# Cache pages with four rows to a partition, the column of ones as a product, and index keys loaded earlier, in a hybrid decoder layer with PEER experts

**Trace summary.** One profiled execution on the slowest core, in us unless ns is written; L12 is line 12 of the kernel. 1 busy time (PEld: TensorE's weight loads), 2 busy tenths in 40 slices (PEclk: granted clock), 3 DMA queues, 4 the chain that ended last, 5 costly groups with the idle time before them and its releaser, 6 DMA issues.

```text
span 2588.1 us, 32331 instructions
## 1 busy us (share of the span) xinstructions
PE 1944.7 (75%) x10217; PEld 1453.1 (56%) x10217; DVE 1542.3 (60%) x3422; ACT 1100.4 (43%) x1712; POOL 1313.1 (51%) x1156
## 2 busy tenths in 40 slices
PE   4887699965888757977868868767776887686666
PEld 2444466733566446756655755545564776564455
DVE  0434457378678743457788598999563465356441
ACT  1222333303545534544544555544453554344435
POOL 0000000027757844555677577766564566467775
PEclk9989665987988967877977977968888998785657
DMA  6000300129989978899899799989898999988998
GB/s 207 10 5 5 84 1 1 66 98 376 352 300 370 319 243 294 287 335 328 304 352 352 254 336 357 336 301 356 297 331 289 316 350 332 363 320 325 374 360 307
DMA packets 281545, 685.28 MB, mean 265 GB/s; under 512 B 69729, under 2 KB 122338, under 8 KB 281378
## 3 DMA queue, kind: packets, MB, share of 16 engines
q0 software_dynamic: 165888, 604.05, 64.3%
q1 hardware_dynamic: 110386, 69.76, 9.1%
q10 hardware_dynamic: 5104, 9.45, 1.1%
HBM read 679.38 MB, written 3.76 MB: 264 GB/s over the span
## 4 chain that ended last, share of the span: by engine, by line
PE 33%; POOL 17%; DVE 15%; issue 14%; DMA 7%; SPq 6%; ACT 4%; DVEq 2%; ACTq 1%; another core or an unknown queue 1%; POOLq 0%
POOL region L542 17%; PE ps L1810 6%; DVE region L1371 5%; DMA region<-in_peer_v,region 4%; PE ps L1400 3%; SPq L427 3%; PE ps L1560 3%; DVE region L1278 2%; PE ps L1623 2%; SPq L431 2%; PE ps L1520 2%; DVE stat L1275 2%; DMA region<-in_peer_u,region 2%; PE ps L1492 2%; PE ps L1501 2%
## 5 line engine op out<-in xcount | busy, mean ns | idle before, releaser
L542 POOL DMA_INDIRECT region<-in_peer_u,region x576 | 658.6, 1143 | 793.0 <-PE ps L1520 561.7
L1810 PE MATMUL ps<-ident,region 128*128 128x128 f32 x4608 | 774.8, 325 | 354.3 <-ACT region L902 269.4
L902 ACT ACTIVATE region<-region 128x1024 f32<-128x1024 f32 x576 | 659.5, 1146 | 744.5 <-DMA region<-in_peer_v,region 713.5
L1371 DVE SCALAR_TENSOR_TENSOR region<-region 128x1024 f32<-128x1024 f32 x576 | 700.9, 1223 | 418.4 <-DMA region<-in_peer_u,region 375.9
L1810 PEld LDWEIGHTS ps<-ident,region 128*128 128x128 f32 x4608 | 639.9, 168 | 512.6 <-ACT region L902 306.6
L542 POOL DMA_INDIRECT region<-in_peer_v,region x576 | 654.3, 1136 | 466.4 <-PE ps L1810 292.8
L1623 PE MATMUL ps<-w_uk_s,region 128*128 128x512 f32 x544 | 275.1, 631 | 0.0
L1623 PEld LDWEIGHTS ps<-w_uk_s,region 128*128 128x128 f32 x544 | 100.2, 205 | 72.8 <-issue 72.8
L1400 PE MATMUL ps<-region 128*128 128x512 f32 (+1 forms) x320 | 128.3, 562 | 11.4 <-ACT region L575 11.4
L1400 PEld LDWEIGHTS ps<-region 128*128 128x128 f32 x320 | 63.4, 200 | 75.5 <-issue 62.3
L777 ACT ACTIVATE region<-ps 128x512 f32<-128x512 f32 x136 | 79.1, 581 | 45.8 <-PE ps L1623 38.7
(11 more groups left out here) (284 smaller groups left out, 2479.1 us busy)
## 6 DMA issues: line engine op xcount, KB each, us to landing
region<-in_cache_b_ckv SPq DMA_DIRECT2D x128, 128.0 KB
region<-in_w_peer_q SPq DMA_DIRECT2D x3, 4096.0 KB, 24.0
region<-in_peer_u,region POOLq DMA_INDIRECT x576
region<-in_peer_v,region POOLq DMA_INDIRECT x576
region<-in_cache_a_k SPq DMA_DIRECT2D x128, 64.0 KB
region<-in_cache_a_v SPq DMA_DIRECT2D x128, 64.0 KB
region<-in_w_in ACTq DMA_DIRECT2D x3, 2048.0 KB, 21.2
region<-in_w_out SPq DMA_DIRECT2D x4, 1024.0 KB
```

The costliest lines, as they stand in the source:

```text
L542: pool.indirect_dma_start(ring[:, r, :], None, a[table], bass.IndirectOffsetOnAxis(ap=experts[:, t, n:n + 1], axis=0)).then_inc(landed[r], 16)
L902: sc(ring[:, r, :], ring[:, r, :], ACT.Copy, scale=wts[:, t % 2, n:n + 1]).then_inc(S["scaled_row"], 1)
L1371: v.scalar_tensor_tensor(ring[:, r, :], ring[:, r, :], 1.0, hbuf[:, t % 2, :], ALU.mult, ALU.mult, accum_out=acts[:, t % 2, n:n + 1]).then ...
L1810: last = te.matmul(ps[6 + c // 4][:, (c % 4) * P:(c % 4 + 1) * P], ring[:, r, c * P:(c + 1) * P], ident[:], is_transpose=True, start=(n == ...
```

**Starting point.**

| what | value |
|---|---|
| time, median of 3 | 2599.91 us (2585.31 to 2600.45) |
| the profiled execution's own time | 2589.96 us |
| its span in the trace | 2588.1 us |
| busy: TensorE, VectorE, GpSimd, ScalarE | 1944.7, 1542.3, 1313.1, 1100.4 us |
| granted clock of TensorE, mean | 0.81 |
| DMA packets | 281545, of them 69729 under 512 B |

**Computes.**

```python
def index_scores(qi, wi, ki):                     # mixer A chooses 256 of 2056 keys
    s = relu(einsum('nqhd,nld->nqhl', qi, ki))
    return einsum('nqh,nqhl->nql', wi, s)
...
k_g, v_g = cache_a_k[phys, off], cache_a_v[phys, off]
out_a = attend_selected(qa, k_g, v_g, idx <= qpos[None, :, None])
...
def page_part(phys_pg):                           # mixer B, latent attention
    k, v = mla_keys(cache_b_ckv[phys_pg], cache_b_kpe[phys_pg], w_uk, w_uv, g_k_b)
    s = einsum('nqhd,nshd->nhqs', qb, k) * scale_b
    m = s.max(axis=-1); p = exp(s - m[..., None])
    return m, p.sum(axis=-1), einsum('nhqs,nshd->nhqd', p, v)
...
def peer_ffn(...):                                # per token: 8 heads x 16 experts
    act = gelu(einsum('td,thkd->thk', xb, peer_u[e]))
    return einsum('thk,thkd->td', g * act, peer_v[e])
```

**Patch.** A page's 128 rows go to 32 partitions, four consecutive rows to each, so a partition's part of a page is one contiguous piece four times as long; four pages share a block of four slots. The order of keys in the slots changes with it, and the index scores are put back in order when ScalarE copies them out. The column of ones leaves the buffers of values; a second product of the same weights with four columns of a constant tile gives the sum. The first two loads of index keys get their own part (idx_in), at step 106; the use begins at step 116. The key, value and weight buffers of mixer A begin behind w_peer_q, which therefore stays and is loaded twice, not three times; the second half of w_out is loaded once mixer A has ended. Mixer B takes 50 steps for a sequence, before 55, mixer A 15, before 12, and the other parts shift.

```diff
-        c_s = pages_of_c.view(NPG + 1, DC + 1)
+        c_s = pages_of_c.view(NPG + 1, DC)
...
-        w_out_1 = Region(X_END, KEPT_END).view(KD, SEQ)
+        w_out_1 = Region(KEPT_END - KD * SEQ, KEPT_END).view(KD, SEQ)
...
-        X = Region(0, X_END)
+        X = Region(KD * D, X_END)
         k_s = X.view(NPG + 1, P)
-        v_s = X.view(NPG + 1, P + 1)
+        v_s = X.view(NPG + 1, P)
...
-        C_PAGES = [(0, 6), (6, 12), (12, NPG + 1)]
-        chain_b = [(f"b{b}", 24 + 55 * b, 24 + 55 * (b + 1), MB) for b in range(NB)]
-        chain_a = [("c0b", 0, 56, MC), ("r1", 56, 66, MR), ("c1", 66, 116, MC), ("idx", 116, 164, 2 + NB * MI), ("rows", 164, 170, 6),
...
+        C_PAGES = [(0, 4), (4, 12), (12, NPG + 1)]
+        chain_b = [(f"b{b}", 24 + 50 * b, 24 + 50 * (b + 1), MB) for b in range(NB)]
+        chain_a = [("c0b", 0, 54, MC), ("r1", 54, 62, MR), ("c1", 62, 106, MC), ("idx_in", 106, 107, 2), ("idx", 116, 151, NB * MI), ("rows", 151, 155, 6),
+                   ("y0", 155, 158, 3), ("top0", 158, 174, 10), ("r2", 174, 184, MR), ("c2", 184, 228, MC), ("top1", 228, 260, 20),
+                   ("r3", 260, 268, MR), ("c3", 268, 310, MC), ("top2", 310, 352, 34), ("sel", 352, 355, 4), ("a_init", 355, 357, 2), ("y1", 357, 359, 3)]
+        at = 362
...
-            chain_a.append((f"a{b}", at, at + 12, MA))
-            at += 12
+            chain_a.append((f"a{b}", at, at + 15, MA))
+            at += 15
...
+            def load_page(b, g, buf, flat, s):
+
+                x, i = g // 4, g % 4
+                page = flat[ds(page_of(b, g), 1)].rearrange("a (p j) c -> (a p) j c", j=4)
+                sp.dma_start(buf[32 * i:32 * i + 32, 4 * x:4 * x + 4, :], page).then_inc(s, 16)
+
...
-                    sp.dma_start(buf[:, g, 0:w], flat[ds(page_of(b, g), 1)].rearrange("a p c -> (a p) c")).then_inc(s, 16)
+                    load_page(b, g, buf, flat, s)
...
+                    if q < 4:
+                        dst = i_row[0:NTOK, 4 * P * q:4 * P * q + 4 * P].rearrange("t (p j) -> t j p", j=4)
+                        src = ps[3 + 2 * (q % 2)][0:NTOK, :].rearrange("t (j p) -> t j p", j=4)
...
                 hold(sp, S["ao_kept"], NB)
-                load_w_pq()
+                load_w_out(w_out_1, SEQ, SEQ, S["w_out_s_in"])
...
-                        last = te.matmul(ps[4][0:NTOK, 0:DC + 1], s_s[:, g, :], c_s[:, g, :], start=(g == 0), stop=(g == NPG))
+                        te.matmul(ps[4][0:NTOK, 0:DC], s_s[:, g, :], c_s[:, g, :], start=(g == 0), stop=(g == NPG), skip_group_check=True)
+                        last = te.matmul(ps[4][0:NTOK, DC:DC + 4], s_s[:, g, :], ones[:, 0:4], start=False, stop=(g == NPG), skip_group_check=True)
...
-                    last = te.matmul(ps[3][0:NTOK, 0:P + 1], sa_s[:, g, :], v_s[:, g, :], start=(g == 0), stop=(g == NPG))
+                    te.matmul(ps[3][0:NTOK, 0:P], sa_s[:, g, :], v_s[:, g, :], start=(g == 0), stop=(g == NPG), skip_group_check=True)
+                    last = te.matmul(ps[3][0:NTOK, P:P + 4], sa_s[:, g, :], ones[:, 0:4], start=False, stop=(g == NPG), skip_group_check=True)
```

More of the change, by code:

```diff
@@ L183, in program @@
         a_m = late.view(NTOK)
+        q_blk = late.view(NTOK)
+        oa_s = late.view(P)
         pages_of_c = Region(OT_AT, HBUF_AT)
-        c_s = pages_of_c.view(NPG + 1, DC + 1)
+        c_s = pages_of_c.view(NPG + 1, DC)
         w_out_0 = Region(OT_AT, HBUF_AT).view(KD, SEQ)
-        X_END = 14480
+        X_END = 14720
         mixer = Region(X_END, KEPT_END)
@@ L221, in program @@
         i_all = X.view(NPG + 1, NTOK)
-        X = Region(0, X_END)
+        X = Region(KD * D, X_END)
         k_s = X.view(NPG + 1, P)
-        v_s = X.view(NPG + 1, P + 1)
+        v_s = X.view(NPG + 1, P)
         kT_s = X.view(2, 4, P)
         sa_s = X.view(NPG + 1, NTOK)
-        q_blk = X.view(NTOK)
-        oa_s = X.view(P)
         ps = [ctx.enter_context(nc.psum_tensor(f"ps{i}", [P, 512], F32)) for i in range(8)]
@@ L264, in program @@
             "idx_scored", "idx_relu", "idx_summed", "w_diag", "w_bcast", "compact", "uk_turned", "uk_ready", "q_lat", "qabs_ready",
-            "sk_in", "sk_turned", "skT_ready", "w_out_in", "g_ffn_in", "w_pq_in",
+            "sk_in", "sk_turned", "skT_ready", "w_out_in", "w_out_s_in", "g_ffn_in", "w_pq_in",
             "scored", "biased", "exped", "p_turned", "pT_ready", "attended", "normed_o", "o_turned", "oT_ready", "o_up", "mixed",
@@ L315, in program @@
         MA, MI, MR, MC = 22, 8, 19, 34
-        C_PAGES = [(0, 6), (6, 12), (12, NPG + 1)]
-        chain_b = [(f"b{b}", 24 + 55 * b, 24 + 55 * (b + 1), MB) for b in range(NB)]
-        chain_a = [("c0b", 0, 56, MC), ("r1", 56, 66, MR), ("c1", 66, 116, MC), ("idx", 116, 164, 2 + NB * MI), ("rows", 164, 170, 6),
-                   ("y0", 170, 173, 3), ("top0", 173, 188, 10), ("r2", 188, 196, MR), ("c2", 196, 246, MC), ("top1", 246, 260, 10),
-                   ("r3", 260, 268, MR), ("c3", 268, 312, MC), ("top2", 312, 370, 44), ("y1", 370, 372, 3), ("sel", 372, 376, 4), ("a_init", 376, 379, 2)]
-        at = 379
+        C_PAGES = [(0, 4), (4, 12), (12, NPG + 1)]
[4 more added lines that the diff above has]
+        at = 362
         for b in range(NB):
@@ L325, in program @@
                 at += 2
-            chain_a.append((f"a{b}", at, at + 12, MA))
-            at += 12
-        chain_a += [("lat", 478, 480, 2), ("mixS", 480, 484, 4), ("r4", 486, 496, MR), ("c4", 496, 511, MC), ("y3", 128 * 4 + LAG + 3, 128 * 4 + LAG + 6, 3)]
+            chain_a.append((f"a{b}", at, at + 15, MA))
+            at += 15
+        chain_a += [("lat", at, at + 1, 2), ("mixS", at + 2, at + 5, 4), ("r4", at + 5, at + 12, MR), ("c4", at + 12, at + 27, MC),
+                    ("y3", 128 * 4 + LAG + 3, 128 * 4 + LAG + 6, 3)]
         plan = [[] for _ in range(STEPS)]
@@ L406, in _, with load_w_out @@
             meet(sp, 1)
-            def load_w_out(dst, c0, w):
+            def load_w_out(dst, c0, w, s):
                 for k in range(KVA):
                     rows = a["w_out"][k * G * DH:(k + 1) * G * DH, c0:c0 + w].rearrange("(g d) n -> d g n", g=G)
-                    sp.dma_start(dst[k * DH:(k + 1) * DH, 0:G, :], rows).then_inc(S["w_out_in"], 16)
-                sp.dma_start(dst[:, G:, :], a["w_out"][HA * DH:, c0:c0 + w].rearrange("(c p) n -> p c n", p=P)).then_inc(S["w_out_in"], 16)
+                    sp.dma_start(dst[k * DH:(k + 1) * DH, 0:G, :], rows).then_inc(s, 16)
+                sp.dma_start(dst[:, G:, :], a["w_out"][HA * DH:, c0:c0 + w].rearrange("(c p) n -> p c n", p=P)).then_inc(s, 16)
             def load_w_pq():
@@ L417, in _ @@
             sp.dma_start(sk[:], a["peer_sub_keys"].rearrange("h p n d -> n (h p) d")).then_inc(S["sk_in"], 16)
-            load_w_out(w_out, 0, D)
+            load_w_out(w_out, 0, D, S["w_out_in"])
             sp.dma_start(g_ffn[:], row("g_norm_ffn", D)).then_inc(S["g_ffn_in"], 16)
@@ L427, in page_of, with load_pages @@
                 return sp.value_load(pages[0:1, b * NPG + g:b * NPG + g + 1], min_val=0, max_val=NPHYS - 1)
-            def load_pages(b, g0, g1, buf, w, flat, new, s):
+            def load_page(b, g, buf, flat, s):
+                x, i = g // 4, g % 4
+                page = flat[ds(page_of(b, g), 1)].rearrange("a (p j) c -> (a p) j c", j=4)
+                sp.dma_start(buf[32 * i:32 * i + 32, 4 * x:4 * x + 4, :], page).then_inc(s, 16)
+            def load_pages(b, g0, g1, buf, flat, new, s):
                 for g in range(g0, min(g1, NPG)):
-                    sp.dma_start(buf[:, g, 0:w], flat[ds(page_of(b, g), 1)].rearrange("a p c -> (a p) c")).then_inc(s, 16)
+                    load_page(b, g, buf, flat, s)
                 if g1 > NPG:
-                    sp.dma_start(buf[0:NT, NPG, 0:w], o[new][b * NT:(b + 1) * NT, :]).then_inc(s, 16)
+                    sp.dma_start(buf[0:NT, NPG, :], o[new][b * NT:(b + 1) * NT, :]).then_inc(s, 16)
             def load_c(b, i):
-                load_pages(b, *C_PAGES[i], c_s, DC, a["cache_b_ckv"], "s_b_ckv", S[f"c_in{i}"])
+                load_pages(b, *C_PAGES[i], c_s, a["cache_b_ckv"], "s_b_ckv", S[f"c_in{i}"])
             def load_pe(b):
-                load_pages(b, 0, NPG + 1, pe_s, DR, a["cache_b_kpe"], "s_b_kpe", S["pe_in"])
+                load_pages(b, 0, NPG + 1, pe_s, a["cache_b_kpe"], "s_b_kpe", S["pe_in"])
             def load_k(b):
-                load_pages(b, 0, NPG + 1, k_s, P, a["cache_a_k"].rearrange("a p h d -> a p (h d)"), "s_a_k", S["k_in"])
+                load_pages(b, 0, NPG + 1, k_s, a["cache_a_k"].rearrange("a p h d -> a p (h d)"), "s_a_k", S["k_in"])
             def load_v(b):
-                load_pages(b, 0, NPG + 1, v_s, P, a["cache_a_v"].rearrange("a p h d -> a p (h d)"), "s_a_v", S["v_in"])
+                load_pages(b, 0, NPG + 1, v_s, a["cache_a_v"].rearrange("a p h d -> a p (h d)"), "s_a_v", S["v_in"])
             def load_kidx(b):
                 for g in range(NPG):
```

(36 more changed lines are left out.)

**Outcome.** Change in run time: +2.8%.

The changed kernel takes 2670.18 us (median of 10, 2655.91 to 2683.23) where the kernel before took 2599.97 us in the same runs: ratio 1.0276, 95% interval 1.0245 to 1.0306. It is slower by about 70 us. The profiled execution took 2675.91 us, its span is 2674.1 us; its mean granted TensorE clock is 0.789, where it was 0.810.

What follows compares the result with a forecast made beforehand. The prediction took the DMA engines to bound the loop of expert steps. Its terms, 25 + 25 + 6 - 10 = 46 us off 2600 us, gave 2554 us, range 2505 to 2592 us.

Steps and rivals of the forecast that it cites:

- The DMA engines bound the loop: In the loop of expert steps the kernel is bound by its DMA engines, busy 0.93 and 0.99 in two stretches.
- Longer page packets save 25 us: Page and weight loads: four times longer page packets, 235 us would be 192 us; of these 43 us, 25 counted.
- Earlier index keys give 25 us: Index part: key loads issued nine or ten steps before first use save 18 us, with later key waits 25 us.
- The sum products cost 10 us at the end: Mixers: 272 added four-column products take up to 98 us of TensorE, of which 10 us reach the end.
- The forecast's own sentence for the slower side: In every mixer, TensorE blocked by sum products lets the ring fill, 5 us in each of 16 parts: 2625 us; slower 0.07.
- A weight load less, 6 us off: Third load of w_peer_q (4 MB) goes, 11 us; second half of w_out waits for mixer A, giving back about 5.

**Why the prediction was wrong.**

The forecast was 46 us off (2554 us), and 70 us came on: 2670.18 us against 2599.97. The main cause is the new place of the pages, 32 neighbouring partitions for each: with the old layout put back alone, the changed kernel takes 2629.85 us, which is 1.0104 of the kernel before in place of 1.0276, 45 us less. The second is the product for the sum: with 240 of its 272 products left out and the rest as changed, it takes 2647.15 us, ratio 1.0167, 28 us less. With both it takes 2586.14 us, ratio 0.9956.

- **"The DMA engines bound the loop": right for the most part.** From 560 us to the end they are busy for 0.92 of the time before and 0.90 now. It is also why the change hurts: from 586 to 610 us, where the first latent pages come, they are busy throughout both before and after, and move 383 and 274 GB/s. But work of TensorE alone was worth 28 us, so they don't bound it everywhere.
- **"Longer page packets save 25 us": wrong, and this step failed.** It took the rate of the expert queue, whose transfers meet all 128 partitions, for packets that meet 32. A latent row of 1 KB took 46 ns, so 184 ns for four; the packet of four took 220 ns. The page packets took about 138 us for each engine before and take 138 us now. And packets of the expert ring, which the change doesn't touch, rose from a mean of 179.4 to 186.0 ns, 60 us for each engine. With the same packets on partitions four apart over all 128, page packets take 159 ns and the ring's 180.7 ns. On partitions two apart within 64, page packets take 182 ns and the ring's 186.3 ns, and the kernel takes 36 us more than with four apart. So it is neither the length nor adjacency alone, but that a page stays in one half of 64 partitions, or at least spans no more than that; the runs don't separate these two. The Trainium skill, SBUF — State Buffer, section "Door 1: The DMA port swizzle", says that partition bits 2 to 4 and bit 6 choose one of 16 ports. By that rule 32 adjacent partitions and the stride of two meet 8 ports, the stride of four all 16. The ring's packets in all three runs agree with it; that page packets are faster two apart (182 ns) than side by side (220 ns) it doesn't explain. That ring packets rose too is like what the Trainium skill, DMA: Bandwidth & Descriptors, section "Back-pressure in remote DMA", says of transfers between cores, where a saturated port also stalls the other queues of the source engine. No run here shows the fabric itself.
- **"Earlier index keys give 25 us": the wait went, the time did not.** TensorE's wait for keys fell from 28.9 us to 7.4 us, but steps 118 to 198, which hold the index part, took 335 us before and 336 us after. SyncE issues one page every 1.09 us (80 in 87.6 us), and the eight sequences' 128 issues are 140 us, beside those of mixer B; before, 64 took 72.1 us, about the same pace. In the chain that ended last, from 925 to 1060 us, SyncE's two lines for a page, reading its number and issuing it, have 37.5% now and had 21.8% before. The change also cut the part from 48 to 35 steps. With 48 steps put back, steps 118 to 150 took 134 us and not 156, but the parts pressed together behind them took it back, and the time, 2664.06 us or ratio 1.0241, can't be told from the changed kernel's. The forecast costed one wait and not the pace of the queue behind it. That this pace is what ate the 20 us fits these rows, but 140 us of issues are not half of the 335, and no run changed the pace alone.
- **"The sum products cost 10 us at the end": right mechanism, size off.** They cost 28 us of the kernel's time. (TensorE's own busy time for 240 of them was 58 us, where the forecast had up to 98 for 272.) In mixer B, where they come in three pieces for a sequence, the steps show no cost. In mixer A, where they are one piece, the eight pieces rose from 41.6 to 73.2 us together, the longest from 6.9 to 11.0 us, and these 32 us are nearly what was measured. The ring of eight rows didn't cover it: in the piece of 11.0 us the DMA engines were busy for 0.66 of the time. The price hangs on TensorE's granted clock: 1.9 us for a piece at 1.00 (5.86 against 3.98), while five of the eight pieces now ran at 0.50 or 0.51 and took 10.8 to 11.0 us. The forecast's own sentence for the slower side, blocked TensorE, had 5 us for each of 16 parts; it is about 3.5 us for each of 8.
- **"A weight load less, 6 us off": not tested by itself.** The plan, the keys and the weight loads together are worth 11 us, ratio 0.9956 with the old layout and few sum products.

The forecast gave a slower kernel a chance of 0.07 and named TensorE alone for it. The larger part of the loss, the place of the pages, stood in it as a gain.

Open is why stride 4 brings nothing, 2679.27 us, although its packets are as fast as the old ones. A page costs SyncE 1.26 us to issue there and not 1.09. With the step of two the ring's packets are as in the changed kernel, SyncE's issue is as long as with stride 4, and the kernel is 42 us slower than the changed one; so a stepped destination has a price of about the size of the missing gain. Whether all of it is the issue was not tried.

**What to carry to other kernels.**

Before a page is packed onto fewer partitions for longer packets, compare the rate of a burst in GB/s and not its busy share, and compare placings of the 32 partitions: within one half of 64 the burst ran at 274 to 291 GB/s here, across both at 380. Time the whole kernel too, since the placing that mended the rate gave no time back. A slow write holds up transfers of other queues as well. When a load is moved earlier, count the issues of its queue over the whole part: if they are the pace, an earlier first load only moves the wait. A product added behind each of 17 others was dear here where they form one piece that holds a ring back, dearer still at the lower clock, and no cost was seen where the piece is cut in three; whether the cutting is the reason was not tried.

**What the runs showed of the hardware.**

- A DMA to 32 partitions in one half of 64 slows the packets of another queue: ring packets of 4 KB had a 90th percentile of 227 ns in place of 169 ns, and of 167 ns with the 32 partitions four apart over all 128. Their median stayed at 159 ns.
- A stepped destination has a price in the issuing queue. A latent page on 32 partitions four apart cost SyncE a median of 472 ns for an issue, on 32 adjacent 315 ns, and with a row on each of 128 partitions 333 ns.
- Longer packets do save DMA time where the partitions are spread: before, page packets of 128 B to 1 KB took 138 us for each engine in all; with stride 4 the same bytes took about 115 us, on 32 adjacent partitions 138 us again. The forecast's 25 us for this term is close to those 23 us of DMA time, which the placing lost and which no run turned into time of the kernel.
